# Cross-attention in a transformer layer: probabilities weigh the memory's rows before the value weights, and half of the keys are made later

**Trace summary.** The page is one execution under the profiler, slowest core; times in us unless marked ns, Lnnn a source line. Parts: engine busy times, 40 slices in busy tenths (PEclk is TensorE's granted clock), DMA queues, the critical chain, the costliest instruction groups (busy, mean ns, idle before and its releaser), DMA issues.

```text
span 331.6 us, 4879 instructions; the slowest of 8 cores (330.5 to 331.6 us)
## 1 busy us (share of the span) xinstructions
PE 323.8 (98%) x1884; PEld 282.6 (85%) x1884; DVE 263.3 (79%) x328; ACT 233.5 (70%) x337; POOL 9.7 (3%) x11
## 2 busy tenths in 40 slices
PE   8899999999999999999999999999999999999993
PEld 8799999988788888899998888888888888888883
DVE  2588788899779766998898484979898997797744
ACT  4579998875678536558784594667899887797713
POOL 0000000000000019000000000000000000000000
PEclk9999999999999999999999999999999999999998
DMA  7999995259600030759799959939999999999601
GB/s 187 312 314 304 333 339 199 70 206 278 246 2 1 2 126 2 253 155 343 222 322 332 355 180 303 330 128 293 320 331 354 341 350 349 341 347 352 230 3 63
DMA packets 13671, 78.90 MB, mean 238 GB/s; under 512 B 1648, under 2 KB 2128, under 8 KB 5584
## 3 DMA queue, kind: packets, MB, share of 16 engines
q1 hardware_dynamic: 13360, 78.38, 71.1%
q10 hardware_dynamic: 288, 0.22, 0.2%
HBM read 78.06 MB, written 0.52 MB: 237 GB/s over the span
## 4 chain that ended last, share of the span: by engine, by line
PE 92%; DMA 3%; DVE 2%; ACT 1%; SPq 1%; issue 1%; DVEq 0%; ACTq 0%
PE ps L1577 27%; PE ps L1579 27%; PE ps L1578 27%; DMA w_raw<-wk_in 3%; PE ps L1775 3%; PE ps L1807 2%; PE ps L1815 1%; PE ps L1837 1%; SPq L597 1%; PE ps L1641 0%; PE ps L1828 0%; PE ps L1610 0%; PE ps L1638 0%; SPq L593 0%; PE ps L1613 0%
## 5 line engine op out<-in xcount | busy, mean ns | idle before, releaser
L667 ACT ACTIVATE w_parts<-w_raw 128x2048 fp32r<-128x2048 f32 x40 | 75.7, 1909 | 2.1 <-DMA w_raw<-w_in 2.1
L1106 DVE TENSOR_TENSOR w_parts<-w_raw,w_parts 128x2048 fp32r<-128x2048 f32 x22 | 50.2, 2288 | 5.8 <-ACT w_parts L667 5.5
L1577 PE MATMUL ps<-w_parts,a_hi 128*128 128x512 f32 (+1 forms) x132 | 51.3, 389 | 0.0
L1578 PE MATMUL ps<-w_parts,a_hi 128*128 128x512 f32 x120 | 46.8, 390 | 0.0
L667 ACT ACTIVATE w_hi<-w_raw 128x2048 fp32r<-128x2048 f32 x22 | 41.7, 1912 | 1.8 <-DMA w_raw<-w_in 1.7
L1578 PE MATMUL ps<-w_raw_lo,a_hi 128*128 128x512 f32 (+1 forms) x100 | 38.1, 381 | 0.0
L1577 PE MATMUL ps<-w_hi,a_hi 128*128 128x512 f32 x88 | 34.9, 397 | 0.0
L1106 DVE TENSOR_TENSOR w_raw_lo<-w_raw,w_parts 128x2048 fp32r<-128x2048 f32 x15 | 33.8, 2284 | 0.5 <-ACT w_parts L667 0.5
L1577 PE MATMUL ps<-w_parts,xt_hi 128*128 128x272 f32 x112 | 32.5, 291 | 0.2
L1579 PE MATMUL ps<-w_parts,xt_raw_lo 128*128 128x272 f32 x112 | 31.9, 284 | 0.0
L1578 PE MATMUL ps<-w_parts,xt_hi 128*128 128x272 f32 x112 | 31.8, 284 | 0.0
(11 more groups left out here) (238 smaller groups left out, 720.0 us busy)
## 6 DMA issues: line engine op xcount, KB each, us to landing
w_raw<-w_in SPq DMA_DIRECT2D x62, 1024.0 KB, 12.1
xr_raw<-xr_in SPq DMA_DIRECT2D x7, 512.0 KB, 9.2
xt_raw<-xt_in SPq DMA_DIRECT2D x6, 512.0 KB, 7.4
w_raw<-wk_in SPq DMA_DIRECT2D x3, 528.0 KB, 10.4
mem_raw<-mem_in SPq DMA_DIRECT2D x1, 1024.0 KB, 5.9
w_raw<-wk_in SPq DMA_DIRECT2D x2, 264.0 KB, 5.0
own_x<-first_in SPq DMA_DIRECT2D x2, 256.0 KB, 5.1
xt_raw<-first_in SPq DMA_DIRECT2D x2, 256.0 KB, 6.6
```

The costliest lines, as they stand in the source:

```text
L667: return A.activation(dst, src, ACT.Copy, scale=scale)
L1106: V.tensor_tensor(lo_of(u), raw_of(u), hi_of(u).bitcast(F32), ALU.subtract).then_inc(w_lo_ready, 1)
L1577: T.matmul(dst, a_hi, b_hi, start=start, stop=False)
L1578: T.matmul(dst, a_hi, b_lo, start=False, stop=False)
```

**Starting point.**

| | before |
|---|---|
| median of 3 runs | 333.5 us (333.33 to 333.76) |
| the profiled execution: time, span of its slowest core | 333.38 us, 331.6 us |
| spans of the 8 cores | 330.5 to 331.6 us |
| TensorE (PE) busy | 323.8 us, 98% |
| weight loads (PEld) busy | 282.6 us, 85% |
| VectorE (DVE) busy | 263.3 us, 79% |
| ScalarE (ACT) busy | 233.5 us, 70% |
| GpSimd (POOL) busy | 9.7 us, 3% |
| DMA | 78.90 MB, mean 238 GB/s |

**Computes.**

```python
def rmsnorm(x, g):
    xf = x.astype(jnp.float32)
    y = xf * lax.rsqrt(jnp.mean(xf * xf, axis=-1, keepdims=True) + EPS)
    return (y * g.astype(jnp.float32)).astype(x.dtype)
...
def cross_attention(hn, mem_n, w_q, w_kv, w_o):
    B, S, _ = hn.shape
    M = mem_n.shape[1]
    q = (hn @ w_q).reshape(B, S, XATTN_HEADS, XATTN_DH)
    k, v = jnp.split(mem_n @ w_kv, 2, axis=-1)
    k = k.reshape(B, M, XATTN_HEADS, XATTN_DH)
    v = v.reshape(B, M, XATTN_HEADS, XATTN_DH)
    s = jnp.einsum('bshd,bmhd->bhsm', q, k).astype(jnp.float32) * (XATTN_DH ** -0.5)
    p = jax.nn.softmax(s, axis=-1).astype(v.dtype)
    o = jnp.einsum('bhsm,bmhd->bshd', p, v).reshape(B, S, D_MODEL)
    return o @ w_o
...
    for l in range(DEPTH):
        h = h + parallel_mixer(rmsnorm(h, norm_mix_g[l]), w_in[l], gla_w_gate[l], gla_b_gate[l],
                               gla_norm_g[l], ret_norm_g[l], w_out[l], cos, sin)
        h = h + cross_attention(rmsnorm(h, norm_x_g[l]), rmsnorm(mem, norm_mem_g[l]),
                                xa_w_q[l], xa_w_kv[l], xa_w_o[l])
        h = h + squared_relu_mlp(rmsnorm(h, norm_ffn_g[l]), ffn_w1[l], ffn_w2[l])
    return rmsnorm(h, final_norm_g)
```

**Patch.** For each head the reference computes p (rows W_v). Before, the kernel computes rows W_v, then weighs it; after, it computes (p rows) and multiplies by W_v. The normalising factor of each memory row goes into the probabilities when they are split, and the memory's gains into the weighed rows when those are split. For this the memory is also loaded with its rows on the partitions (1 MB more); ScalarE makes its high part and GpSimd its low part. `weigh_memory` gives the weighed rows in eight steps, four for each pair of heads and each of two blocks of 128 columns, which ScalarE and VectorE split (`pm_hi_of`, `pm_low`) into the tiles of the memory's transpose and of the keys. Products by TensorE: values 96 of 512 columns and weighing 24 of 256 before; weighing rows 96 of 256 and value weights 96 of 256 after. The keys keep 192 products of 256 columns; keys 4 to 7 move behind the queries. The order of units becomes keys 12 and 13, output projection 14 to 17, queries 18 to 21, keys 22 and 23, values 24 to 27, then 28 and on as before. The second half of y is transposed inside the output projection, and h is transposed inside the output projection and the queries, where blocks wait for their operands one k-tile at a time.

```diff
-U_OUT = 16
-U_MV0 = 20
-U_WQ = 22
+U_OUT = 14
+U_WQ = 18
+U_MK2 = 22
+U_MV0 = 24
 U_MV1 = 26
 U_WO = 28
 U_FF = 32
 
 RAW_SLOTS, HI_SLOTS = 5, 4
...
-RAW_JOIN = ((U_OUT + 1, 2), (U_OUT + 3, 1), (U_MV0, 1), (U_FF + 4, 2), (U_FF + 6, 2))
...
-HI_JOIN = ((U_OUT, 2), (U_FF + 2, 2))
+RAW_JOIN = ((U_OUT + 3, 2), (U_WQ + 1, 1), (U_WQ + 2, 1), (U_FF + 3, 2), (U_FF + 5, 2))
+
+HI_JOIN = ((U_OUT + 2, 2), (U_FF + 2, 2))
 
...
+            rows_raw, rows_lo = split_in_place("rows_raw", [P, MT, D], r1)
+            rows_hi = sb("rows_hi", [P, MT, D], F32R, r1)
...
+        def of_memory_tile(ap, m):
+
+            return ap.rearrange("p (i m t) -> p m i t", i=2, m=MT)[:, m, :, :]
...
+        PM_BANK, PM_AFTER = (4, 1, 0, 4, 0, 1, 0, 1), (0, 0, 0, 2, 6, 6, 10, 12)
+        pm_parts = (mem_hi, mem_lo), (mk_hi, mk_lo)
...
+            for u in range(U_MK + 1, U_MV0):
+                load_unit(u)
+            sp.wait_ge(s_done, 2)
+            sp.dma_start(rows_raw[:, :, :], mem_rows_in).then_inc(rows_loaded, 16)
+            for u in range(U_MV0, UNITS):
...
+            pool.wait_ge(pm_hi_ready, 1)
+            G.tensor_tensor(rows_lo[:, :, :], rows_raw[:, :, :], rows_hi[:, :, :].bitcast(F32), ALU.subtract).then_inc(pm_lo_ready, 1)
...
-            split_to(U_MK + 4)
+            split_to(U_OUT + 2)
+            y_hi_of(0)
+            mk_hi_of(2)
             head_norm(1)
-            mk_hi_of(2)
-            split_to(U_OUT + 1)
+            split_to(U_OUT + 3)
             mk_hi_of(3)
-            y_hi_of(0)
-            split_to(U_OUT + 2)
-            mk_hi_of(4)
+            split_to(U_OUT + 4)
             y_hi_of(1)
-            mk_hi_of(5)
-            split_to(U_OUT + 3)
-            mk_hi_of(6)
-            split_to(U_OUT + 4)
-            mk_hi_of(7)
+            split_to(U_WQ + 2)
...
             def p_hi_of(b):
                 act.wait_ge(p_turned, b + 1)
-                copy(a0_hi[:, b * 512:(b + 1) * 512], ps[:, P_BANK[b], :]).then_inc(p_hi_ready, 1)
+                for m in range(MT):
+                    last = copy(of_memory_tile(a0_hi[:, b * 512:(b + 1) * 512], m), of_memory_tile(ps[:, P_BANK[b], :], m),
+                                stat[:, 4 + m:5 + m])
+                last.then_inc(p_hi_ready, 1)
+
+            def rows_hi_of():
+                act.wait_ge(rows_loaded, 16)
+                copy(rows_hi[:, :, :], rows_raw[:, :, :]).then_inc(pm_hi_ready, 1)
+
+            def pm_hi_of(j):
+                act.wait_ge(pm_done, j + 1)
+                for e in range(2):
+                    kt = 2 * (j % 4) + e
+                    copy(pm_parts[j // 4][0][:, kt, :], ps[:, PM_BANK[j], e * N_MEM:(e + 1) * N_MEM],
+                         gains[:, G_MEM + kt:G_MEM + kt + 1]).then_inc(pm_hi_ready, 1)
...
+            split_to(U_MK2 + 1)
             q_of(0)
+            split_to(U_MK2 + 2)
             q_hi_of(0)
             q_of(1)
-            split_to(U_WO + 1)
+            split_to(U_MV0 + 1)
+            rows_hi_of()
+            mk_hi_of(4)
+            q_hi_of(1)
             softmax(0)
-            q_hi_of(1)
+            mk_hi_of(5)
+            p_hi_of(0)
+            split_to(U_MV0 + 2)
+            mk_hi_of(6)
+            split_to(U_MV1 + 1)
+            mk_hi_of(7)
+            pm_hi_of(0)
+            pm_hi_of(1)
+            split_to(U_MV1 + 2)
+            pm_hi_of(2)
+            softmax(1)
+            pm_hi_of(3)
+            p_hi_of(1)
             split_to(U_WO + 2)
...
-            lo_to(U_MK + 4)
-            head_out(1)
-            mk_low(2)
+            lo_first_half()
             dve.wait_ge(rm_spread, 1)
             V.tensor_copy(rm_all[:, :], ps[:, NORM_BANK, 256:256 + N_MEM])
-            mk_low(3)
-            lo_to(U_OUT + 1)
             y_lo_of(0)
-            mk_low(4)
+            lo_to(U_OUT + 2)
+            head_out(1)
+            lo_to(U_OUT + 3)
+            mk_low(2)
+            lo_first_half()
             y_lo_of(1)
-            mk_low(5)
-            lo_to(U_OUT + 3)
-            mk_low(6)
             lo_to(U_OUT + 4)
...
+            def weights_low(b):
+                dve.wait_ge(p_hi_ready, b + 1)
+                c = slice(b * 512, (b + 1) * 512)
+                for m in range(MT):
+                    last = V.scalar_tensor_tensor(of_memory_tile(a0_lo[:, c], m), of_memory_tile(ps[:, P_BANK[b], :], m), stat[:, 4 + m:5 + m],
+                                                  of_memory_tile(a0_hi[:, c], m).bitcast(F32), ALU.mult, ALU.subtract)
+                last.then_inc(p_lo_ready, 1)
+
+            def pm_low(j):
+                for e in range(2):
+                    kt = 2 * (j % 4) + e
+                    hi, lo = pm_parts[j // 4]
+                    dve.wait_ge(pm_hi_ready, 1 + 2 * j + 2)
+                    V.scalar_tensor_tensor(lo[:, kt, :], ps[:, PM_BANK[j], e * N_MEM:(e + 1) * N_MEM], gains[:, G_MEM + kt:G_MEM + kt + 1],
+                                           hi[:, kt, :].bitcast(F32), ALU.mult, ALU.subtract).then_inc(pm_lo_ready, 1)
...
             memory_keys(1)
-            memory_keys(2)
+            memory_keys(2, LOWER)
 
             pe.wait_ge(diag_ready, 1)
             for m in range(MT):
                 last = T.matmul(ps[:, NORM_BANK, 256 + m * P:256 + (m + 1) * P], ones[:, :], diag[:, m, :], start=True, stop=True)
             last.then_inc(rm_spread, 1)
-            memory_keys(3)
 
             def turn_y(g):
                 pe.wait_ge(y_ready, g + 1)
                 turn(Y_BANK[g], 0, yc[:, g * 512:(g + 1) * 512], 4).then_inc(y_turned, 1)
 
             turn_y(0)
-            memory_keys(4)
-            turn_y(1)
-            for o in range(5, KT):
-                memory_keys(o)
-
-            def both_blocks(u0, a_hi, a_lo, banks, ready, done, inside=None):
+            memory_keys(2, UPPER)
+            memory_keys(3)
+
+            def both_blocks(u0, a_hi, a_lo, banks, ready, done, inside):
...
-            both_blocks(U_OUT, a1_hi, a1_lo, OUT_BANK, y_operand, out_done)
-            memory_values(0, 0)
-            pe.wait_ge(y_lo_ready, KT)
-            turn_h(0, 0)
-            turn_h(0, 1)
-            memory_values(0, 1)
+            def o_operand(kt):
+                pe.wait_ge(o_hi_ready, kt // HALF_KT + 1)
+                pe.wait_ge(o_lo_ready, kt // HALF_KT + 1)
+
+            both_blocks(U_OUT, a1_hi, a1_lo, OUT_BANK, y_operand, out_done,
+                        {(0, 0): (3, lambda: turn_y(1)), (1, 1): (2, lambda: turn_h(0, 0))})
...
+            def weigh_memory(b, pairs):
+
 
                 pe.wait_ge(p_hi_ready, b + 1)
                 pe.wait_ge(p_lo_ready, b + 1)
-                pe.wait_ge(mv_lo_ready, 2 * b + 2)
-                for i in range(2):
-                    hd = 2 * b + i
-                    for m in range(MT):
-                        c, v = slice((2 * hd + m) * P, (2 * hd + m + 1) * P), slice(hd * DH, (hd + 1) * DH)
-                        last = three(ps[:, PV_BANK[b], i * DH:(i + 1) * DH], a0_hi[:, c], a0_lo[:, c], mv_hi[:, m, v], mv_lo[:, m, v],
-                                     m == 0, m == MT - 1)
-                last.then_inc(pv_done, 1)
+                pe.wait_ge(pm_hi_ready, 1)
+                pe.wait_ge(pm_lo_ready, 1)
+                c = slice(b * 512, (b + 1) * 512)
+                for i in pairs:
+                    j = 4 * b + i
+                    if j == 0:
+                        pe.wait_ge(q_lo_ready, 2)
+                    if j == 1:
+                        pe.wait_ge(mk_lo_ready, KT - 1)
+                    if PM_AFTER[j]:
+                        pe.wait_ge(pm_lo_ready, 1 + PM_AFTER[j])
+                    for e in range(2):
+                        t = slice((2 * i + e) * P, (2 * i + e + 1) * P)
+                        for m in range(MT):
+                            last = three(ps[:, PM_BANK[j], e * N_MEM:(e + 1) * N_MEM], rows_hi[:, m, t], rows_lo[:, m, t],
+                                         of_memory_tile(a0_hi[:, c], m), of_memory_tile(a0_lo[:, c], m), m == 0, m == MT - 1)
+                    last.then_inc(pm_done, 1)
...
+            def weigh_values(b, kts):
+
+                hi, lo = pm_parts[b]
+                for kt in kts:
+                    for i in range(2):
+                        u, c = (U_MV0, U_MV1)[b] + kt // HALF_KT, kt % HALF_KT * HB + i * DH
+                        if not i:
+                            pe.wait_ge(pm_hi_ready, 1 + KT * b + kt + 1)
+                            pe.wait_ge(pm_lo_ready, 1 + KT * b + kt + 1)
+                            if kt % HALF_KT == 0:
+                                unit_ready(u)
+                        t = slice(i * P, (i + 1) * P)
+                        last = three(ps[:, PV_BANK[b][i], 0:DH], hi[:, kt, t], lo[:, kt, t],
+                                     hi_of(u)[:, c:c + DH], lo_of(u)[:, c:c + DH], kt == 0, kt == KT - 1)
+                if kts[-1] == KT - 1:
+                    last.then_inc(pv_done, 1)
...
```

(156 more changed lines are left out.)

19 lines of the change are left out of this document (5 added, 14 removed).

**Predicted.** TensorE, 98% busy, was taken to bound the stretch, so a removed product is worth its pace and a new wait its length. 333.5 - 2.8 + 1.8 = 332.5 us, range 331.0 to 334.8 us.

**Effect.** Slower: a run takes 0.68% more time than it did.

| | before | after |
|---|---|---|
| median of 6 runs | 333.48 us (333.26 to 333.78) | 335.78 us (335.06 to 336.30) |
| ratio to before | | 1.0068, 95% interval 1.0057 to 1.0079 |
| the profiled execution: time, span of its slowest core | 333.38 us, 331.6 us | 336.30 us, 334.4 us |
| spans of the 8 cores | 330.5 to 331.6 us | 329.9 to 334.4 us |
| TensorE, VectorE, ScalarE, GpSimd busy on that core | 323.8, 263.3, 233.5, 9.7 us | 323.8, 270.0, 239.7, 14.4 us |

The change makes the kernel 2.3 us slower. The first thing to see is the spread of the cores (the view of cores of the kernel after; spans and mean granted clock of TensorE). Two cores are faster than any core of before, and three are more than 2 us above the slowest core of before, all at the same clock.

What follows compares the result with a forecast made beforehand.

Steps and rivals of the forecast that it cites:

- The saving: TensorE's values and weighing: 25.4 us before, 192 products of 256 columns at 0.1175 us, 22.6 us, after; saves about 2.8 us.
- That wait: Chain of probabilities, weighed rows and their sixteen evacuations, where ScalarE gains about 5.8 us of work: 0.5 us given back.
- What the new order gives back: 1.8 us: about 1 us waiting for unit 21, 0.3 us at turns of h and y, 0.5 us in the probabilities chain.
- The reason given for the latter: Query weights: TensorE wants unit 21 at about 177.3, it is ready near 178; TensorE waits about 1 us.
- the 1.7 us forecast: SyncE's queue before unit 19: the second half of y, waited for there, comes an estimated 1.7 us later.
- GpSimd's subtraction and the extra megabyte find idle time: GpSimd's added subtraction and the extra megabyte's load: claimed to fit idle time, with no term in the sum.
- The strongest way to the other side: Late second half of y delays later loads 3 us or more, new chain stalls TensorE 2 us: 335.0 us; slower, chance 0.27.

Runs made afterwards that it cites:

- thin load: Changed kernel loading only the first 128 of 1,024 columns of the memory's rows, same queue place, instruction sizes kept; ratio to before 0.9976 (0.9956 to 0.9996).

**Why the prediction was wrong.**

The prediction was 332.5 us, 1.0 us faster than before, from 2.8 us saved and 1.8 us given back. The time was 335.8 us, 2.3 us slower and outside the range of 331.0 to 334.8 us. The main cause is the place of the extra 1 MB load of the memory's rows in the queue: it made the first megabyte of the value weights (unit 24) up to 2.8 us late, and through the order of ScalarE's work that delay also moved GpSimd's subtraction onto one of VectorE's. Below, "the stretch" is the time on TensorE from the first product of the mixer's outputs to the transpose of the second h, which took 86.3 us on every core before.

**The saving was right.** Making and weighing the values was priced at 25.4 us before and 22.6 us after. By the starts of TensorE's products it was 25.6 us before (22.77 and 2.84) and 23.4 us after (12.0 for weighing rows, 11.4 for value weights). Of the latter sum 0.5 us is a wait for weighed rows and the refill behind it, so a little over 2.7 us were saved. That wait was forecast at 0.5 us and belongs to what is given back.

**What the new order gives back was nearly right on the best core.** 1.8 us were forecast; there the stretch became 0.5 us shorter, so 2.2 us were given back. Of these the products of the three projections (the mixer's output, the queries, the cross-attention's output) cost 1.57 us more (33.23 against 31.66 us), with a gap of 0.4 us at the transpose of h and of 0.5 us at the second half of the queries. The reason given for the latter missed: it was to be the last unit of query weights (unit 21), late by the DMA; it was the low part of the unit before it (unit 20), which VectorE had ready only at 175.44 us while ScalarE's half was done at 170.83. The second half of y was 1.8 us later than before, counted from the mixer's outputs (12.7 against 10.9 us), close to the 1.7 us forecast.

**The step that failed is "GpSimd's subtraction and the extra megabyte find idle time".** It was set at nothing and cost 2.6 to 2.8 us on the three slowest cores (a stretch of 88.3 to 88.6 us where the best core has 85.7), and the slowest core is what is timed. The queue is idle elsewhere, but the load was placed ahead of unit 24, behind the queue's 9.9 us wait for the second half of y: the DMA idled during that wait (busy share 0.11 from 157 to 162 us on the slowest core) and was busy throughout from then until the unit landed (1.00, at 319 GB/s). So unit 24 came up to 2.8 us after ScalarE was ready. ScalarE's order holds the high part of the rows and of a block of keys behind that unit, which cost TensorE up to 0.9 us; and it moved GpSimd's subtraction so far back that VectorE could not finish a half subtraction of 1.2 us before 4.1 us had passed, which cost TensorE another 1.42 us. On three further cores this second wait, of 0.7 to 1.4 us, stood alone. With the load issued five units earlier in the queue, and all else the same, both waits went on all cores and the ratio to before was 0.9989 (0.9970 to 1.0008) where the change has 1.0068; run side by side on one chip the two had 1.0050 (1.0032 to 1.0067) for the change and 1.0005 (0.9972 to 1.0038) with the early load, and all but one execution with the early load (338.1 us) were 1.3 us or more below the fastest of the change (334.3 to 334.7 against 336.0 us). With an eighth of the megabyte the ratio was 0.9976 (0.9956 to 0.9996). With GpSimd's subtraction cut to 64 columns only the wait of 1.42 us went, and the ratio was 1.0007 (0.9985 to 1.0029).

**The strongest way to the other side** named 335.0 us through late loads and a stalled chain. It came near in size and in kind, but laid the lateness to the wait for y. With the megabyte loaded early the queue still waited for y, and unit 24 was in time on every core, so that wait alone does not make it late. With an eighth of the rows' bytes in the old place the delay of unit 24 fell from 1.5 to 0.4 us on average over the cores and from 2.8 to 1.5 us at the most; what part the wait for y has in that rest is open.

**What stays open.** With both waits gone the forecast gain of 1.0 us (a ratio of 0.997) still does not show clear of noise: the early load gave 0.9989 and 1.0005. Its slowest stretch was 86.15 us in one profiled execution and 86.83 us in the other, about what it was before; the load now comes ahead of query weights, and some cores waited for the low part of h (up to 0.9 us). The first 145 us, whose order of work did not change, ended up to 0.7 us later on the slowest core of the profiled execution (147.08 against 146.41 us). In single executions the kernels with short subtraction, early load and thin load show 147.0, 146.4 and 147.2 us as their latest. Whether that is more than chance, and whether the additional input has a part in it, was not tried.

**What to carry to other kernels.**

Where a kernel is bound by one engine that never waits, a new load has to be placed by the first unit behind it in the queue, and by what the engine that reads this unit holds behind it. A load that fits the idle total can still be in front of the wrong unit; look for a stretch in which the DMA idles, and issue the load ahead of the wait in the queue that leaves it idle. And look at all cores: core 1 showed the change as a gain of 1.2 us (329.9 against 331.1 us) while the slowest core, which is what is timed, was 2.8 us above the slowest of before in the same execution.

**What the runs showed of the hardware.**

A subtraction of VectorE with both operands in SBUF (1.2 us alone) did not end before GpSimd's subtraction of 2,048 columns had: on all eight cores of the changed kernel, of the early load and of the thin load, it ended 1.07 to 1.09 us after GpSimd's end, whether it had begun 0.6 us or 3.1 us before that end. GpSimd had begun first each time. Three VectorE operations during the same 4.6 us that read PSUM or a single SBUF operand took their usual 0.69, 0.41 and 0.68 us. The Trainium skill, SBUF — State Buffer, section "SBUF: two separate sides", says that a VectorE operation with two SBUF inputs and a GpSimd operation that reads SBUF take turns at a shared port pair, each holding it for its whole instruction. By that rule, the trace agrees: 4.14 us on core 0 and 2.73 us on core 1.

GpSimd's subtraction of 128x2048 took 4.60 us. The Trainium skill, GPSIMD Engine Reference, section "Elementwise — side-by-side cycle accounting", has 4,497 ns for an addition of that size, which the trace bears out within 3%.

The same kernel's cores differed by up to 4.5 us in one execution at granted clocks of 0.995 to 1.000; before the change they differed by 1.1 us. Between the slowest and the fastest core 2.7 us of the 4.5 lie in the changed stretch, where the one load was 2.6 us late on the slowest core and in time on the fastest; 1.75 us lie ahead of that stretch and have no cause shown.
